# Sample stage of an 8-core decoder layer on Trainium2: input weights loaded as f32 and cast on chip, scores of the next sequence issued ahead, GDN states updated by fused steps

## The edit

It touches the constants, the sample attention and the sample GDN; the later stages are as they were, with the same work.

- **Weights.** `w_in` comes by SP's queue as f32 into three staging tiles `w_st` (128 x 2824 f32 each, one eighth of the weights). The first three pieces are issued in the constants stage, behind the small parameters and ahead of `tbl`. ACT casts pieces 0, 3, 6 into `w_in_bf`, DVE pieces 1, 4, 7, POOL pieces 2, 5. SP issues piece kc (3 to 7) when piece kc - 3 has been cast; `nk_s` and `nv_s` are issued behind the last of them. PE waits for the last cast of each engine where it waited for the eight transfers.
- **POOL's list.** `xbs` and `cK` first, then `cVa`, then `S_b`; the masks are made in bf16 directly (`k.smb`), which takes away DVE's cast `smb`. POOL's two casts come behind the masks.
- **The loop.** The scores of sequence s + 1 are issued ahead of the values of s.
- **States.** Both halves of the states are loaded at the start of the stage into two buffers. DVE builds `vnh` by 16 instructions [64 x 512] right behind `vns` and ahead of the wait for `o3`. PE makes one product of 512 columns in place of four of 128, with three banks. DVE computes `S_f * abc + product` by one `scalar_tensor_tensor` [128 x 128] for each sequence and head, 64 in all; POOL's products and `Stm` are gone. Each half is stored when it is done.

```diff
 MAGIC = 12582912.0
+NST_W = 3
...
             s.dma_start(out=k.cw[:, j, :], in_=k.conv_w[j].rearrange("(c p) -> p c", p=128)).then_inc(*const_in.did())
+        for kc in range(NST_W):
+            s.dma_start(out=k.w_st[kc][:], in_=k.w_in[kc * 128:(kc + 1) * 128, :]).then_inc(*k.w_st_in[kc].did())
...
+    act_c = Steps(k, "w_cast_act", "k0 k3 k6")
+    dve_c = Steps(k, "w_cast_dve", "k1 k4 k7")
+    pool_c = Steps(k, "w_cast_pool", "k2 k5")
+    casts = (act_c, dve_c, pool_c)
+
+    def w_cast(e, copy, steps, kcs):
+
+        for kc in kcs:
+            e.wait_ge(*k.w_st_in[kc % NST_W].at(kc // NST_W + 1))
+            copy(out=k.w_in_bf[:, kc, :], in_=k.w_st[kc % NST_W][:]).then_inc(*steps.did(f"k{kc}"))
+
     def pool(p):
-        for kc in range(8):
-            p.dma_start(out=k.w_in_bf[:, kc, :], in_=k.w_in[kc * 128:(kc + 1) * 128, :]).then_inc(*k.w_in_at[kc].did())
+        p.dma_start(out=xbs[:], in_=k.x_s).then_inc(*xs_in.did())
+        p.dma_start(out=cK[:], in_=k.ck.rearrange("s r c -> r s c")).then_inc(*ck_in.did())
         p.memset(k.mix_all[:, NT, :], 0.0).then_inc(*k.mix_zero.did("z"))
-        p.dma_start(out=xbs[:], in_=k.x_s).then_inc(*xs_in.did())
-        p.dma_start(out=k.S_b[:], in_=k.sg.rearrange("s h k v -> k (s h) v")).then_inc(*state_in.did())
-        p.dma_start(out=cK[:], in_=k.ck.rearrange("s r c -> r s c")).then_inc(*ck_in.did())
...
                 *cv_in.did())
+        p.dma_start(out=k.S_b[:], in_=k.sg.rearrange("s h k v -> k (s h) v")).then_inc(*state_in.did())
...
                         channel_multiplier=1).then_inc(*pool_s.did("mc4"))
+        w_cast(p, p.tensor_copy, pool_c, (2, 5))
...
         s.dma_start(out=scs[:], in_=k.sc).then_inc(*sc_in.did())
+        for kc in range(NST_W, 8):
+            s.wait_ge(*casts[kc % 3].at(f"k{kc - NST_W}"))
+            s.dma_start(out=k.w_st[kc % NST_W][:], in_=k.w_in[kc * 128:(kc + 1) * 128, :]).then_inc(
+                *k.w_st_in[kc % NST_W].did())
...
         s.wait_ge(*k.out_s.all())
+
+    def scores(t, s):
+        for jk in range(2):
+            if s:
+                t.wait_ge(*act_s.at(f"e{jk}_{s - 1}"))
+            t.matmul(k.f[jk][:, 0:256], lhsT=cKT[jk * 64:(jk + 1) * 64, s, :],
+                     rhs=qTs[jk * 64:(jk + 1) * 64, :, :].rearrange("p c t -> p (c t)"), start=True,
+                     stop=True).then_inc(*pe_s.did(f"s{jk}_{s}"))
...
             if c == 0:
-                for kc in range(8):
-                    t.wait_ge(*k.w_in_at[kc].at(1))
+                t.wait_ge(*act_c.at("k6"))
+                t.wait_ge(*dve_c.at("k7"))
+                t.wait_ge(*pool_c.at("k5"))
...
         t.wait_ge(*cv_in.at(2))
+        scores(t, 0)
         for s in range(NS):
-            for jk in range(2):
-                if s:
-                    t.wait_ge(*act_s.at(f"e{jk}_{s - 1}"))
-                t.matmul(k.f[jk][:, 0:256], lhsT=cKT[jk * 64:(jk + 1) * 64, s, :],
-                         rhs=qTs[jk * 64:(jk + 1) * 64, :, :].rearrange("p c t -> p (c t)"), start=True,
-                         stop=True).then_inc(*pe_s.did(f"s{jk}_{s}"))
+            if s + 1 < NS:
+                scores(t, s + 1)
...
                    in_=k.f[g][:, 0:ncg * 48].rearrange("p (c s r) -> p c s r", c=ncg, s=NS)).then_inc(*act_s.did(f"e{g}"))
+        w_cast(a, a.copy, act_c, (0, 3, 6))
...
         v.wait_ge(*pool_s.at("m3"))
-        v.tensor_copy(out=k.smb[:], in_=smf[:]).then_inc(*dve_s.did("smb"))
-        v.tensor_scalar(out=k.nsmb[:], in0=smf[:], scalar1=-1.0, scalar2=None, op0=ALU.mult).then_inc(*dve_s.did("nsmb"))
+        v.tensor_scalar(out=k.nsmb[:], in0=k.smb[:], scalar1=-1.0, scalar2=None, op0=ALU.mult).then_inc(*dve_s.did("nsmb"))
+        w_cast(v, v.tensor_copy, dve_c, (1, 4, 7))
...
-    S_in = Landed(k, "sg_in")
+    S_in = [Landed(k, f"sg_in{i}") for i in range(2)]
+    S_f = [sb(f"S_f{i}", [128, 32, 128]) for i in range(2)]
...
         for u, (half, h, g) in enumerate(upd):
-            if g == 0:
-                t.wait_ge(*dve_g.at(f"vh{names[u]}"))
-            if u >= 2:
-                t.wait_ge(*dve_g.at(f"S{names[u - 2]}"))
-            pS3 = k.f[u % 2][:].rearrange("p (s t) -> p s t", s=4)
-            for sl in range(4):
-                ins = t.matmul(pS3[:, sl, :], lhsT=kdcs[:, h, :], rhs=vnh[h % 2][:, half * 8 + g * 4 + sl, :], start=True,
-                               stop=True)
-            ins.then_inc(*pe_g.did(f"S{names[u]}"))
+            lo = half * 8 + g * 4
+            t.wait_ge(*dve_h.at(f"vh{lo + 3}"))
+            if u >= 3:
+                t.wait_ge(*dve_g.at(f"S{names[u - 3]}"))
+            t.matmul(k.f[u % 3][:].rearrange("p (s t) -> p s t", s=4), lhsT=kdcs[:, h, :], rhs=vnh[:, lo:lo + 4, h, :],
+                     start=True, stop=True).then_inc(*pe_g.did(f"S{names[u]}"))
...
                             op=ALU.mult).then_inc(*dve_g.did(f"n{h}"))
+        v.wait_ge(*act_g.at("vn"))
+        for s in range(NS):
+            v.tensor_scalar(out=vnh[:, s], in0=vns[:], scalar1=k.rowm[:, s:s + 1], scalar2=None, op0=ALU.mult).then_inc(
+                *dve_h.did(f"vh{s}"))
...
                         in1=zss[:].rearrange("p (h d) -> p h d", h=4), op=ALU.mult).then_inc(*dve_g.did("mix"))
+        v.wait_ge(*act_g.at("abc"))
         for u, (half, h, g) in enumerate(upd):
-            if g == 0:
-                if u >= 4:
-                    v.wait_ge(*pe_g.at(f"S{names[u - 3]}"))
-                v.tensor_tensor(out=vnh[h % 2][:], in0=vns[:, h, :].unsqueeze(1).to_broadcast([N, NS, 128]),
-                                in1=k.rowm[:].unsqueeze(2).to_broadcast([N, NS, 128]), op=ALU.mult).then_inc(
-                    *dve_g.did(f"vh{names[u]}"))
+            if h == 0 and g == 0:
+                v.wait_ge(*S_in[half].at(1))
             v.wait_ge(*pe_g.at(f"S{names[u]}"))
-            v.wait_ge(*pool_g.at(f"S{names[u]}"))
-            v.tensor_tensor(out=S_f4[:, g * 4:g * 4 + 4, h, :], in0=k.f[u % 2][:].rearrange("p (s t) -> p s t", s=4),
-                            in1=Stm[g][:], op=ALU.add).then_inc(*dve_g.did(f"S{names[u]}"))
+            for sl in range(4):
+                s = g * 4 + sl
+                col = (half * 8 + s) * 4 + h
+                ins = v.scalar_tensor_tensor(out=S_f4[half][:, s, h, :], in0=S_f4[half][:, s, h, :],
+                                             scalar=abc[:, col:col + 1], in1=k.f[u % 3][:, sl * 128:(sl + 1) * 128],
+                                             op0=ALU.mult, op1=ALU.add)
+            ins.then_inc(*dve_g.did(f"S{names[u]}"))
...
                         in1=k.gnw[0:N, :].unsqueeze(1).to_broadcast([N, 4, 128]), op=ALU.mult).then_inc(*pool_g.did("z"))
-        for u, (half, h, g) in enumerate(upd):
-            if h == 0 and g == 0:
-                p.wait_ge(*S_in.at(half + 1))
-            if u >= 2:
-                p.wait_ge(*dve_g.at(f"S{names[u - 2]}"))
-            p.tensor_tensor(out=Stm[g][:], in0=S_f4[:, g * 4:g * 4 + 4, h, :],
-                            in1=abc3[:, half * 8 + g * 4:half * 8 + g * 4 + 4, h].unsqueeze(2).to_broadcast([128, 4, 128]),
-                            op=ALU.mult).then_inc(*pool_g.did(f"S{names[u]}"))
...
         for half in range(2):
-            if half:
-                s.wait_ge(*S_out.at(1))
-            s.dma_start(out=S_f[:], in_=k.sg[half * 8:(half + 1) * 8].rearrange("s h k v -> k (s h) v")).then_inc(*S_in.did())
+            s.dma_start(out=S_f[half][:], in_=k.sg[half * 8:(half + 1) * 8].rearrange("s h k v -> k (s h) v")).then_inc(
+                *S_in[half].did())
+        for half in range(2):
             s.wait_ge(*dve_g.at(f"S{half}31"))
-            s.dma_start(out=k.ng_s[half * 8:(half + 1) * 8].rearrange("s h k v -> k (s h) v"), in_=S_f[:]).then_inc(
+            s.dma_start(out=k.ng_s[half * 8:(half + 1) * 8].rearrange("s h k v -> k (s h) v"), in_=S_f[half][:]).then_inc(
...
         consts_alloc(k, sb0)
-        with ExitStack() as es:
-            consts(k, sbuf(es))
-            k.turn()
...
             k.w_in_bf = sbuf(es1)("w_in_bf", [128, 8, INC], BF16)
-            k.w_in_at = [Landed(k, f"w_in_at{kc}") for kc in range(8)]
...
                 sample_alloc(k, sbuf(es))
-                with ExitStack() as esa:
-                    sample_attention(k, sbuf(esa))
-                    k.turn()
+                with ExitStack() as esw:
+                    k.w_st = [sbuf(esw)(f"w_st{i}", [128, INC]) for i in range(NST_W)]
+                    k.w_st_in = [Landed(k, f"w_st_in{i}") for i in range(NST_W)]
+                    with ExitStack() as esc:
+                        consts(k, sbuf(esc))
+                        k.turn()
+                    with ExitStack() as esa:
+                        sample_attention(k, sbuf(esa))
+                        k.turn()
```

(8 more changed lines are left out.)

16 lines of the change are left out of this document (6 added, 10 removed).

## The computation

```
proj = x @ w_in                       # x 64 x 1024, w_in 1024 x 2824
q, k, v, qkv_g, z, a, b = split(proj)
# attention: 8 query heads, 2 key heads, window of 128 cached + new keys, exp(score/8), per-head sink
# GDN: short convolution + SiLU, L2-normed q and k, gates g and beta, delta rule over the 4 new tokens:
v_new = u - w @ S                     # S: the state of the sequence and head
o     = q_decayed @ S + attn @ v_new
S_new = S * exp(g_last) + k_decayed.T @ v_new
mix   = concat(attention, gated_rms_norm(o, z)) @ w_out
```

## Where the time went without the edit

| what | value |
|---|---|
| time before, median of 3 runs | 1865.48 us (1861.08 to 1868.54) |
| time of the profiled execution | 1877.87 us |
| its span on core 6, the slowest | 1875.9 us (the 8 cores: 1852.0 to 1875.9) |
| mean granted TensorE clock, by core | 0.770 to 0.781 of 2.4 GHz |
| busy share of the span | PE 56%, DVE 44%, ACT 39%, POOL 31% |

### Profiler output for the unedited kernel

The page is one execution under the profiler, slowest core; times in us unless marked ns, Lnnn a source line. Parts: engine busy times, 40 slices in busy tenths (PEclk is TensorE's granted clock), DMA queues, the critical chain, the costliest instruction groups (busy, mean ns, idle before and its releaser), DMA issues.

```text
span 1875.9 us, 31511 instructions; the slowest of 8 cores (1852.0 to 1875.9 us)
## 1 busy us (share of the span) xinstructions
PE 1052.4 (56%) x9895; PEld 691.0 (37%) x9969; DVE 832.7 (44%) x1862; ACT 740.2 (39%) x1562; POOL 589.6 (31%) x609
## 2 busy tenths in 40 slices
PE   0133306777777787777776637673466656668000
PEld 0111303555555565555554515442222223334000
DVE  1102525646565656565654426664312111112487
ACT  0121005565656565655564314331232224335243
POOL 4122533222223222322221213444411113232487
PEclk9855557888888878897887769785697878889555
DMA  6901038976565665556445055220599999993575
GB/s 106 150 4 45 27 108 104 114 88 80 69 80 68 75 75 74 74 68 81 66 70 7 2 114 198 68 68 9 194 323 323 329 328 303 321 318 132 178 233 180
DMA packets 98512, 246.40 MB, mean 131 GB/s; under 512 B 38077, under 2 KB 47336, under 8 KB 91536
## 3 DMA queue, kind: packets, MB, share of 16 engines
q0 software_dynamic: 52512, 124.73, 39.0%
q1 hardware_dynamic: 45840, 119.65, 20.7%
HBM read 283.66 MB, written 104.16 MB: 207 GB/s over the span
## 4 chain that ended last, share of the span: by engine, by line
PE 26%; DMA 23%; DVE 17%; issue 14%; ACT 11%; POOL 6%; DVEq 1%; POOLq 1%; ACTq 1%; another core or an unknown queue 1%; SPq 0%; PEldq 0%
DMA y_buf<-ys 4%; DVE cb L1483 4%; DMA wb_early<-w_pack,idxw 3%; PE pf L2506 3%; DMA wb_early<-w_pack 3%; DMA mix_all<-w_pack 3%; DMA xbs<-x_s 3%; PE pf L2120 2%; DMA rb<-y_buf,y_row 2%; PE pb L1028 2%; POOL tbl L2357 2%; PE pf L1094 1%; PE pf L1236 1%; DMA w_out_bf<-w_out 1%; PE pf L1141 1%
## 5 line engine op out<-in xcount | busy, mean ns | idle before, releaser
L1483 DVE SCALAR_TENSOR_TENSOR cb<-gT,cw,cb 128x256 f32<-128x256 f32 x288 | 172.7, 602 | 90.4 <-ACT cb L1296 68.2
L2506 PE MATMUL pf<-wb_early,xTu 128*128 128x512 bf16 x312 | 94.0, 456 | 53.2 <-DMA wb_early<-w_pack 36.2
L2609 DVE TENSOR_TENSOR hh<-pf,sg 128x256 bf16<-128x256 f32 x64 | 27.2, 425 | 204.7 <-ACT sg L2542 158.7
L1028 PE MATMUL pb<-xT,w_in_bf 128*128 128x256 bf16 x768 | 112.3, 296 | 3.2 <-issue 1.4
L2120 PE MATMUL pf<-w_out_bf,mixT 128*128 128x512 bf16 (+1 forms) x258 | 73.2, 437 | 62.5 <-ACT mv L2159 28.5
L2616 DVE COPY ys<-pf 128x512 f32<-128x512 f32 x64 | 44.0, 687 | 118.1 <-DMA y_buf<-ys 113.5
L2548 ACT COPY ys<-pf 128x512 f32<-128x512 f32 x64 | 37.5, 585 | 136.4 <-DMA y_buf<-ys 131.9
L1028 PEld LDWEIGHTS pb<-xT,w_in_bf 128*128 128x128 bf16 x768 | 74.5, 105 | 27.3 <-issue 14.3
L1141 PE MATMUL pf<-PT 64*64 64x64 f32 x1024 | 48.5, 237 | 63.4 <-ACT PT L1390 58.3
L2524 ACT COPY xTu<-pb 128x1024 bf16<-128x1024 bf16 x64 | 65.2, 1020 | 42.5 <-PE pb L2470 42.4
L2654 POOL DMA_INDIRECT xg<-x1h,ufix x32 | 32.2, 1008 | 138.5 <-PE pb L2470 134.5
(11 more groups left out here) (536 smaller groups left out, 3002.2 us busy)
## 6 DMA issues: line engine op xcount, KB each, us to landing
y_buf<-ys SPq DMA_DIRECT2D x64, 512.0 KB, 12.1
wb_early<-w_pack SPq DMA_DIRECT2D x20, 1536.0 KB, 25.0
mix_all<-w_pack SPq DMA_DIRECT2D x12, 1536.0 KB, 23.4
w_pack<-w_gate POOLq DMA_DIRECT2D x32, 512.0 KB, 15.5
w_pack<-w_up POOLq DMA_DIRECT2D x32, 512.0 KB, 18.7
w_pack<-w_down POOLq DMA_DIRECT2D x32, 512.0 KB, 22.4
xf<-x_p SPq DMA_DIRECT2D x16, 512.0 KB, 4.4
y_p<-ob SPq DMA_DIRECT2D x16, 512.0 KB, 3.1
```

Of the source, the lines that this page charges most:

```text
L1028: ins = t.matmul(W[c % 2][:, 0:ST], lhsT=k.w_in_bf[:, kc, 768 + c * 128:768 + (c + 1) * 128], rhs=xT[m % 2][:, kc, :], start=kc == 0, stop ...
L1483: v.scalar_tensor_tensor(out=cb[:, c, :], in0=gT[:, c, j:j + ST], scalar=k.cw[:, j, c:c + 1], in1=cb[:, c, :], op0=ALU.mult, op1=ALU.add). ...
L2506: ins = t.matmul(gu[u % 2][:], lhsT=xT[u % 2][:, kc, :], rhs=W[:, :, kc, :], start=kc == 0, stop=kc == 7)
```

## A guess before measuring

No engine limits the sample stages: full transfer engines early, then chains of waits. 10 - 24.2 + 3 - 38.9 = -50.1 us, giving 1827.8 us for the profiled execution and 1815 us for the median, range 1795 to 1832.

## Measured

Change in run time: -3.1%.

The changed kernel takes 1808.2 us (median of 4 runs, 1800.7 to 1822.5); the kernel before, beside it on the same chip, 1867.0 us (4 runs, 1861.1 to 1871.1). The ratio is 0.9694, with a 95% interval of 0.9662 to 0.9726: 57 us less by the ratio, between 51 and 63. Forecast were -50 us and 1815 us (1795 to 1832). In some executions the cores of one die run longer at a lower granted clock, and these are left out of every ratio and median here.

The account below looks back on a forecast made before the run.

Parts of the forecast that it names:

- The rival of one chain: Sample attention loop: each sequence still takes 3.18 us, time 1839 us; chance 0.03.
- the dear steps: GDN state updates: a step costs 0.6 us, the 64 take 20 us more, time 1835 us; chance 0.05.
- the lower clock: Later stages: PE granted less clock than 0.79; at 0.75 it costs 52 us, below that slower; chance 0.03.
- Part 1: Weight loads and casts: chunks start later, +10 us, bounds -6 and +15.
- At that ratio 12288 small packets let 181 of the 640 weight rows by: Weight loads: at 68 small packets to one row, most weights come when the small packets are gone.
- The term of 23.7 us: Weight loads: small-packet transfers of `cVa` and `S_b`, formerly behind the weights, now lie among them.
- The ratio of 68: Queue sharing during weight loads: 68 small packets pass for each large row, from 3877 against 57.
- the weights pass first: Weight loads: large rows go ahead of small packets; this part -6 us, time 1799 us; chance 0.12.
- T: Start of the sample attention stage, forecast at 29.1 us instead of 17.6.
- T + 40: Weight loads, bound with weights ahead of small packets: last four pieces, landing and cast end 40 us after attention starts.
- Part 3: GDN head: `vnh` moved ahead contends with POOL's `qTh`, delaying `o1ss`; +3 us, bounds 0 and +6.6.
- Part 4: GDN state updates to next stage: 64 DVE steps of 0.29 us, 16 waits of 0.05, one store; -38.9 us.

Follow-up runs that it names:

- timed alone: Kernel before with only the new weight loads and casts, POOL's new order and bf16 masks; old loop and old GDN: ratio 0.9991.
- `S_b` behind the casts: Changed kernel with POOL issuing the load of `S_b` behind its two weight casts instead of ahead of the masks: 1807.1 us.
- the first casts ahead: Changed kernel with DVE's cast of piece 1 and POOL's cast of piece 2 moved ahead of the masks: 1810.0 us, one run.
- The table first: Changed kernel with the `tbl` store issued ahead of the three weight pieces instead of behind them: 1807.2 us, one run.

## Afterwards

### Why the prediction was right, and where it missed

**Right.** The sign, the range, and which stages would move; the 50 us lie just outside the timed 51 to 63. The chunks' lower bound of 75 us held for the mean (76.8) and not for every core (74.3). The loop is exact: 24.2 us, and the block of 3.19 us for two sequences is the chain of the earlier trace rows, as the forecast had it. The rival of one chain, the dear steps and the lower clock all fell: 26.5 us, 0.26 us a step, 0.80 for 0.79.

**Part 1, the step that missed: "At that ratio 12288 small packets let 181 of the 640 weight rows by".** Forecast +10 with bounds of -6 and +15, measured +2.8 in the whole change and no more than +4 timed alone. The start (29.1 forecast, 28.6 measured) and the casts (2.8, 2 to 3 and 1.9 forecast; 2.54, 2.53 and 1.62) were right. The term of 23.7 us, all small packets ahead of most weights, was not: from the start of attention to the chunks it took 48.2 us for 58.8. The ratio of 68 was read from a stretch in which SP's queue had one small transfer to give, 288 KB of `nc_s`. The rows with two streams flowing say one to one; small packets alone go by only in the first few us behind an issue, 4 us behind that of piece 4.

The rival "the weights pass first" had the sharing nearer, and its wait for the masks was right: it put DVE's cast of piece 1 at T + 19, and it started at T + 18.0 (45.70 - 27.75). What its T + 40 lacked is behind that: 10.9 us from the issue of piece 4 to its cast, and 5.0 a piece for the three that follow (14.9 in all) instead of 4.6. The chunks came at T + 47.3 on core 6. `S_b` behind the casts and the first casts ahead both bring them to about T + 41 on the mean, but neither stands for that bound, since DVE's first cast is at T + 15.2 in the one and at the start in the other, so the likeness to T + 40 is chance. Each of the two also moves something else, POOL's list or the issue of the small packets. That the reloads come late, and that small packets fill the time, is shown; how much each costs by itself is shown on one core only, by the working under `S_b` behind the casts.

The Trainium skill, "DMA: Bandwidth & Descriptors" (Queues, rings and completion order), says that an engine goes round the queues packet by packet. The 176 to 174 of 58 to 64 us agree, if a turn of either queue holds equally many of them; the counts don't tell how many. The same page's typical packet of 9 to 17 descriptors, from which the forecast worked out an estimate of +5, came nearer to the +2.8 than my row did, but for a ratio that was not seen either.

**Part 3: forecast +3, measured +1 to +1.5.** The two engines did exclude each other, and it was POOL that went first, with `o1ss` late by 1.5 on the mean for 2.4. The term was 4.8 us for the 16 `vnh` and 4.2 for POOL; it measured 4.28 and 3.8 (8.05 less 4.28). The head as a whole grew by only 0.9 us, because from `o1ss` to the output it took 6.3 us for 7.0. The Trainium skill, "GPSIMD Engine Reference" (Specifications), says that GpSimd shares its SBUF interfaces with VectorE; the trace agrees, with 335 ns for one `vnh` and 2249 for one beside `qTh`. How the two engines divide the time instruction by instruction was not tried by itself.

**Part 4: forecast -38.9, measured -41.6.** The two mis-sized terms are the step (0.29 forecast, 0.26 measured: 64 of them 1.9 us less) and the 16 waits of 0.05, which are not there. The -41.6 lies at the bound for 0.25 a step, -41.5. The split is 18.5 for the buffers and 23.1 for the steps and `vnh`.

**The rest.** The forecast held that it would stay at 1599 us, and a different length would prove it wrong. It was 1583.3 on core 6. This test failed as it was set, and it was badly chosen: the same code took times up to 21 us apart from profile to profile, so it could neither support nor refute anything of this size.

The prediction of -50 thus came close to the timed -57 with a part 1 that was 7 us too dear, and parts 3 and 4 that were 5 us too cautious together: 12 us by the stages (-62.4 for -50.1). All three erred the same way, so nothing cancelled; that the time shows only 7 of the 12 lies within its interval.

**What stays open.** The table first, the first casts ahead and `S_b` late each act on the start, and the last two act on the same window, so they can't be added. All three together were not tried, and no version was timed against the changed kernel closely enough to be called faster. What keeps rows that are already issued waiting for 4 us behind small packets, what the two cores of a pair share, so that core 6 gained nothing from the first casts ahead and core 7 twice the mean, and why the rest varies between profiles was not looked into.
